# Direct float32 products, in place of three products on high and low operands, for queries, keys and gates of the first block's two mixers

### Which function is being tuned?

```python
def even_layer(h, ...):                 # odd_layer: the same with one kind of heads
    hn = rms_norm(h, norm_g)
    proj = hn @ w_in                    # 1024 x 4096 (+ 4 forget columns): queries, keys, values, gates z
    qa, ka, va, qb, kb, vb, f_logit, z = jnp.split(proj, cuts, axis=-1)
    ...                                 # norms of the heads, rope, attention
    mixed = jnp.concatenate([oa, ob], axis=-1) * jax.nn.silu(z)
    return h + mixed @ w_out

def per_layer_embedding(h, p_i, w_ple, w_gate):
    return h + (p_i @ w_ple) * jax.nn.sigmoid(h @ w_gate)

def first_block(x, ...):
    h = x
    for i in range(2):
        h = even_layer(h, ...) if i == 0 else odd_layer(h, ...)
        h = per_layer_embedding(h, p[i], w_ple[i], w_gate[i])
    return h
```

### What does the change do?

`VALUES = 8` becomes `DIRECT = 32`: all 32 halves of both mixers are plain float32 products on the raw tile and the normed input. High and low parts are kept for the output projection and for the embedding gate; their first two halves are still split beside halves 30 and 31. The split of the normed input goes away on ScalarE and VectorE. A tile is now released after the products of its second half, where it was released as they began.

```diff
-VALUES = 8
+DIRECT = 32
...
 # TensorE, mixer()
                 def dense(h):
                     kind, tile, m, c = halves[h]
-                    if h >= VALUES:
-                        split_products(layer, h - VALUES, ph1["x_hi"], ph1["x_lo"], h == VALUES and wait_split)
-                        return
                     if m == 0:
                         taken["tile"] = take_tile()
                     w = taken["tile"]
                     bank, full = take_bank()
...
                     for kc in range(KC):
                         wait_normed(kc)
-                        mm = pe.matmul(bank[:, 0:COLS], hn[:, kc, m * P:(m + 1) * P],
-                                       w[:, kc * COLS:(kc + 1) * COLS], start=kc == 0, stop=kc == KC - 1)
+                        if kind == "v":
+                            mm = pe.matmul(bank[:, 0:COLS], hn[:, kc, m * P:(m + 1) * P],
+                                           w[:, kc * COLS:(kc + 1) * COLS], start=kc == 0, stop=kc == KC - 1)
+                        else:
+                            mm = pe.matmul(bank[:, 0:SEQ], w[:, kc * COLS + m * P:kc * COLS + (m + 1) * P],
+                                           hn[:, kc, 0:SEQ], start=kc == 0, stop=kc == KC - 1)
...
 # ScalarE, mixer()
-                for kc in range(KC):
-                    act.wait_ge(sem("normed"), b_n + kc + 1)
-                    nc.scalar.activation(ph1["x_hi"][:, kc, :], hn[:, kc, 0:SEQ], ACT.Copy).then_inc(sem("hn_hi_ready"), 1)
...
-                    if h + FIRST_AHEAD >= VALUES:
-                        first_weight(layer, h + FIRST_AHEAD - VALUES)
+                    if h + FIRST_AHEAD >= DIRECT:
+                        first_weight(layer, h + FIRST_AHEAD - DIRECT)
...
 # VectorE, mixer()
-                for kc in range(KC):
-                    dve.wait_ge(sem("hn_hi_ready"), KC * layer + kc + 1)
-                    V.tensor_tensor(ph1["x_lo"][:, kc, :], hn[:, kc, 0:SEQ], ph1["x_hi"][:, kc, :].bitcast(F32),
-                                    ALU.subtract).then_inc(sem("hn_split"), 1)
...
-                    if h + FIRST_AHEAD >= VALUES:
-                        split_low(halves_first[layer], h + FIRST_AHEAD - VALUES, first_half)
+                    if h + FIRST_AHEAD >= DIRECT:
+                        split_low(halves_first[layer], h + FIRST_AHEAD - DIRECT, first_half)
```

More of the change, by code:

```diff
@@ L451, in blend_halves @@
     return halves
-VALUES = 8
+DIRECT = 32
 def first_halves(order, layer):
     name, out = MIXERS[layer]["name"], MIXERS[layer]["out"]
-    halves = [Half(kind, order.index((name, 0, tile)), m, 0, KC, c) for kind, tile, m, c in mixer_halves(layer)[VALUES:]]
+    halves = [Half(kind, order.index((name, 0, tile)), m, 0, KC, c) for kind, tile, m, c in mixer_halves(layer)[DIRECT:]]
     for kind, at in (("out", order.index((out, 0, 0))), ("gate", order.index(("w_gate", layer, 0)))):
@@ L1515, in dense @@
                     bank, full = take_bank()
-                    taken["v"] = (turns.n - 1) % BANKS, (turns.n - 1) // BANKS
+                    if kind == "v":
+                        taken["v"] = (turns.n - 1) % BANKS, (turns.n - 1) // BANKS
                     for kc in range(KC):
                         wait_normed(kc)
-                        mm = pe.matmul(bank[:, 0:COLS], hn[:, kc, m * P:(m + 1) * P],
-                                       w[:, kc * COLS:(kc + 1) * COLS], start=kc == 0, stop=kc == KC - 1)
+                        if kind == "v":
+                            mm = pe.matmul(bank[:, 0:COLS], hn[:, kc, m * P:(m + 1) * P],
[3 more added lines that the diff above has]
+                                           hn[:, kc, 0:SEQ], start=kc == 0, stop=kc == KC - 1)
                         if kc == 0:
@@ L1525, in dense @@
                         release_tile()
-                def wait_split(kc):
-                    pe.wait_ge(sem("hn_split"), KC * layer + kc + 1)
                 def forget():
@@ L2423, in mixer @@
                 first_used[0] = tally("w_used", len(halves_first[layer]) - 1)
-                b_n = tally.seen["normed"] - KC
-                for kc in range(KC):
-                    act.wait_ge(sem("normed"), b_n + kc + 1)
-                    nc.scalar.activation(ph1["x_hi"][:, kc, :], hn[:, kc, 0:SEQ], ACT.Copy).then_inc(sem("hn_hi_ready"), 1)
                 def dense(h):
                     kind, tile, m, c = halves[h]
-                    if h + FIRST_AHEAD >= VALUES:
-                        first_weight(layer, h + FIRST_AHEAD - VALUES)
+                    if h + FIRST_AHEAD >= DIRECT:
+                        first_weight(layer, h + FIRST_AHEAD - DIRECT)
                     bank, free = full_bank()
```

### Where does the old version spend its time?

One profiled execution on the slowest core, in us unless ns is written; L12 is line 12 of the kernel. 1 busy time (PEld: TensorE's weight loads), 2 busy tenths in 40 slices (PEclk: granted clock), 3 DMA queues, 4 the chain that ended last, 5 costly groups with the idle time before them and its releaser, 6 DMA issues.

```text
span 2508.4 us, 44782 instructions
## 1 busy us (share of the span) xinstructions
PE 2323.4 (93%) x18836; PEld 1981.9 (79%) x18836; DVE 1557.3 (62%) x2527; ACT 1010.4 (40%) x1702; POOL 76.5 (3%) x148
## 2 busy tenths in 40 slices
PE   7899888999999998887878999999999999999998
PEld 6679767888888776676766888888888888778997
DVE  6767776755567776767555755557654444576654
ACT  3456345632322447643323532323432322455543
POOL 0000000000001000000000000000000000000000
PEclk9999989999999999988988999999999999999999
DMA  8325523444446321000003344445344444213653
GB/s 292 104 74 179 198 88 109 144 137 149 145 162 212 140 84 51 1 4 3 21 4 118 109 138 148 151 160 187 116 146 154 136 169 151 88 35 111 226 185 135
DMA packets 55927, 311.10 MB, mean 124 GB/s; under 512 B 5936, under 2 KB 9392, under 8 KB 28080
## 3 DMA queue, kind: packets, MB, share of 16 engines
q1 hardware_dynamic: 32944, 224.75, 26.1%
q0 software_dynamic: 20736, 75.51, 9.2%
q10 hardware_dynamic: 2048, 7.98, 0.8%
HBM read 307.16 MB, written 1.05 MB: 123 GB/s over the span
## 4 chain that ended last, share of the span: by engine, by line
PE 72%; DVE 17%; ACT 7%; issue 3%; DMA 1%; DVEq 0%; ACTq 0%; SPq 0%
PE bank L1677 16%; PE bank L1684 16%; PE bank L1680 16%; PE bank L1772 2%; PE bank L1489 2%; PE bank L1492 2%; PE bank L1496 2%; PE bank L1519 1%; DVE one_products L2763 1%; PE bank L1306 1%; PE bank L1313 1%; PE bank L1309 1%; DVE ms L2826 1%; DVE one_w_lo L2859 1%; PE bank L1382 1%
## 5 line engine op out<-in xcount | busy, mean ns | idle before, releaser
L2859 DVE TENSOR_TENSOR w_lo<-ring,w_hi 128x1024 fp32r<-128x1024 f32 (+1 forms) x195 | 232.2, 1192 | 374.9 <-ACT w_hi L2259 374.9
L1677 PE MATMUL bank<-ffn_x_hi,w_hi 128*128 128x512 f32 x984 | 383.0, 389 | 0.0
L1680 PE MATMUL bank<-ffn_x_lo,w_hi 128*128 128x512 f32 x984 | 382.8, 389 | 0.0
L1684 PE MATMUL bank<-ffn_x_hi,w_lo 128*128 128x512 f32 x984 | 382.8, 389 | 0.0
L2259 ACT ACTIVATE w_hi<-ring 128x1024 fp32r<-128x1024 f32 (+1 forms) x195 | 200.2, 1028 | 261.0 <-PE bank L1680 230.0
L2763 DVE SCALAR_TENSOR_TENSOR ms<-mod_rows,c_silu 128x1024 f32<-128x1024 f32 x216 | 263.5, 1220 | 1.9
L1677 PEld LDWEIGHTS bank<-ffn_x_hi,w_hi 128*128 128x128 f32 x984 | 184.7, 188 | 38.9 <-DVE w_lo L2859 0.6
L1684 PEld LDWEIGHTS bank<-ffn_x_hi,w_lo 128*128 128x128 f32 x984 | 184.7, 188 | 38.3
L1680 PEld LDWEIGHTS bank<-ffn_x_lo,w_hi 128*128 128x128 f32 x984 | 184.7, 188 | 38.2
L1677 PE MATMUL bank<-ffn_h_hi,w_hi 128*128 128x512 f32 x484 | 189.1, 391 | 0.0
L1684 PE MATMUL bank<-ffn_h_hi,w_lo 128*128 128x512 f32 x484 | 188.3, 389 | 0.0
(11 more groups left out here) (542 smaller groups left out, 5485.6 us busy)
## 6 DMA issues: line engine op xcount, KB each, us to landing
ring<-in_stream SPq DMA_DIRECT2D x211, 1024.0 KB, 4.9
mod_rows<-in_mod_stream POOLq DMA_DIRECT2D x144, 512.0 KB, 4.0
one_const<-in_one ACTq DMA_DIRECT2D x1, 1665.0 KB, 13.5
mix_const<-in_two ACTq DMA_DIRECT2D x1, 1440.0 KB, 6.4
win_const<-in_win ACTq DMA_DIRECT2D x1, 1216.0 KB, 5.2
x<-in_x SPq DMA_DIRECT2D x4, 256.0 KB, 4.3
c_silu<-in_c SPq DMA_DIRECT2D x1, 1024.0 KB, 10.1
x<-in_x SPq DMA_DIRECT2D x1, 1024.0 KB, 25.3
```

The costliest lines, as they stand in the source:

```text
L1677: mm = pe.matmul(bank[:, 0:tok], w_high, hi, start=k == 0, stop=False)
L1680: mm = pe.matmul(bank[:, 0:tok], w_high, lo, start=False, stop=False)
L1684: mm = pe.matmul(bank[:, 0:tok], w_low, hi, start=False, stop=last)
L2859: V.tensor_tensor(low[:, 0:h.nk, :], raw_half(h), high[:, 0:h.nk, :].bitcast(F32), ALU.subtract).then_inc(sem("w_split"), 1)
```

### How fast was the old version?

| | before |
|---|---|
| median of three runs | 2511.28 us |
| profiled execution, its own time | 2510.24 us |
| its span | 2508.4 us |
| TensorE matmul (PE) busy | 2323.4 us (93%) |
| VectorE (DVE) busy | 1557.3 us (62%) |
| ScalarE (ACT) busy | 1010.4 us (40%) |
| chain that ended last | PE 72%, DVE 17%, ACT 7% |
| one low half of a weight tile, L2859 one_w_lo | 80 times, mean 1224 ns |

### What happened to the run time?

The edit saved 0.95% of the run time.

The changed kernel takes 2484.32 us in the middle of its runs (2483.63 to 2485.53), the kernel before 2511.96 us beside it; the ratio is 0.9905, with a 95% interval of 0.9887 to 0.9922. That is about 24 us less by the ratio, 28 us by the medians. The profiled execution took 2484.31 us, its span 2482.5 us. All of it comes by the end of the second mixer: the first product of its embedding stage (L1564 before, L1563 after) starts at 422.52 us before and at 394.24 us after, 28.3 us earlier in two profiled executions whose spans differ by 25.9 us.

The account below looks back on a forecast made before the run. The prediction took a nearly full TensorE, held up by short waits on VectorE, to bound the two mixers. Entry -9, stretches -1 and clock -2 summed to -12 us: 2499 us, 8 times in 10 between 2478 and 2521 us.

Parts of the forecast that it names:

- Short waits on VectorE, which makes the low weights: Two mixers: nearly full TensorE is held up by short waits on VectorE, which makes low weight halves between norms and softmaxes.
- TensorE's own list gets 33 us longer: Both mixers, 24 halves each: a direct half takes 3.57 us against 2.88 us split, adding 48 x 0.69 = 33 us.
- The gaps take up the extra work, 7 us of idle remain: Four later stretches: 32 us of extra work mostly fall into 40 us of TensorE idle; about 7 us remain.
- The stretches together come out near -1 us: Four later stretches of the mixers: with extra work mostly in the gaps, their time together changes by about -1 us.
- the clock gives 2 us: Same four stretches: the granted clock of 0.88 to 0.95 may rise a little when gaps close; 2 us allowed.
- The entry, 9 us: First mixer, halves 8 and 10: without waits for low weights the queue of head steps moves forward by about 9 us.
- The other side, 2535 us with all gaps kept: Softmax and norm gaps stay, all 33 us land on the path, less 9 at the entry: 2535 us; slower, chance 0.21.

### Why was the prediction right in direction and too small in size?

The forecast was 2499 us, 12 us less than before, within 2478 to 2521 us. Measured were 2484.32 us, a ratio of 0.9905 (0.9887 to 0.9922) to the kernel before, or about 24 us less.

**The main cause.** The change took 24 weight splits per mixer out of the queues of ScalarE and VectorE. Each split was a copy of 1.05 us on ScalarE, made in the attention after the exponentials of a softmax, and a subtraction of 1.23 us on VectorE that had to wait for it, made ahead of the norms and rope that the next unit of attention needs. With this work, and the split of the input, put back into the changed kernel and read by nobody, it took 2511.95 us, 1.0025 of the kernel before: more than the whole gain was gone, about 30 us (1.0025 - 0.9905 = 1.20%). The work without VectorE's wait for ScalarE cost 13 us of this (ratio 0.9956), the wait without the work 11 us (0.9949).

Three stretches were compared in every kernel: the attention of the first mixer, the values and heads of the second, and its attention, 264.65 us together before and 245.28 us after. Both together cost 25.2 us there where the parts cost 6.3 and 7.3. With both, TensorE idles 22.5 us (270.48 - 247.96) and is busy 11 us longer with the same products than in the changed kernel; with one alone it idles 13 to 14 us and is busy at most 2.6 us longer. So of the 11.6 us that only the pair costs, some 7.6 us are busy time of TensorE, at a granted clock of 0.93 and 0.94 in the attention against 0.96 to 1.00 with one alone. How the pair brings this about was not taken apart further.

**Short waits on VectorE, which makes the low weights: the engine was right, the step was another.** The prediction saw TensorE held up by the low weights. In the three stretches before, it waited for them once, for 0.8 us (another 7.1 us stood at the entry of the first mixer); 18.5 us it waited for the queries and keys that VectorE normalizes ahead of the rope products. The splits cost by where they stand in VectorE's and ScalarE's queues, ahead of those steps. That the change took the right work away, and not only the wait that was named, is in part luck.

**TensorE's own list gets 33 us longer: the size was right, the price smaller.** The prediction took 3.57 us for a direct half against 2.88 us for a split one; the trace after has 3.55. But with the three products left as they were, on one pair of weight parts that is split once in each mixer, the kernel took 2472.38 us (ratio 0.9866, 0.9831 to 0.9901), so the longer list costs about 10 us of the 33, with intervals of the two ratios that overlap. TensorE idles 16.1 us in the three stretches of that kernel, where it idles 8.5 us in the changed one.

**The gaps take up the extra work, 7 us of idle remain: right in the main.** TensorE's idle time in the three stretches fell from 36.1 to 8.5 us. The prediction counted a fourth stretch, from half 10 of the first mixer to its first unit of attention, in which 3.1 us remain (31.77 busy of 34.83 us), so 11.5 in all.

**The stretches together come out near -1 us, and the clock gives 2 us: these are the terms that were far too small.** The prediction set the gaps against longer products at the clock of before and allowed 2 us for the clock. In TensorE's account of the three stretches the idle time fell by 27.6 us and the 40 halves in them got 40 x 0.69 = 27.6 us longer, which would cancel; yet the stretches shrank by 19.4 us. TensorE's busy time rose by 8.2 us and not by 27.6, and most of this difference of 19.4 us is the granted clock, which rose from 0.93, 0.95 and 0.89 to 0.98, 0.96 and 1.00. Estimated from the clocks alone it is 13 to 16 us: over the whole length the shares lost before were 0.07 x 101.74 + 0.05 x 70.80 + 0.11 x 92.11 = 20.8 us, after 4.9 us; over TensorE's busy time alone they were 17.7 and 4.7 us. What makes up the rest is not shown.

**But the clock is not a cause that could have been bought alone.** In the kernel before, with the gaps filled by products that nobody reads, the clock in these stretches rose to 0.95, 0.98 and 0.94, and the time went down by only 0.19% (0.05 to 0.32%), some 5 us, though the filling products took time of their own. While the splits are in the loop, TensorE goes on waiting for VectorE, 7.4 us before rope products in the second mixer's attention in that kernel. Once they are gone TensorE sets the pace: in the first mixer's attention it is busy 92.51 of 93.28 us. Nor did the longer products hold the clock up: with the three products left as they were and one split of a weight half in each mixer it was 1.00, 0.97 and 1.00.

**The entry, 9 us: seen in the trace, not all kept.** TensorE no longer waits 4.96 us before the first query half of the first mixer, and the first unit of attention starts 9.0 us earlier. Of this, 2.1 us belong to the two profiled executions and not to the change: the first value products started 0.7 us earlier and took 7.14 us instead of 8.58. With direct products for the first four query and key halves of the first mixer alone the kernel was faster by 0.20% (0.01 to 0.38%), about 5 us, so what the entry is worth at the end is not settled between nearly none and 10 us.

**The other side, 2535 us with all gaps kept.** This was the case in which the gaps belong to the norms and softmaxes themselves and stay. They did not stay: 8.5 of 36.1 us are left. With splits that nobody reads, TensorE idled 22.5 us there, and the direct products took 2511.95 us.

### What carries over to other kernels?

Work that prepares operands a step ahead looks free when its engine is 60% busy. Ask where it stands in the engine's queue: between two steps of a loop that goes round several engines it lengthens the loop, and a hand-over between two engines inside it can cost again (here 11 us alone, 30 us with the work). When such work goes away and TensorE becomes the one that sets the pace, price its list at the clock it will then be granted and not at the one of before; and when the idle time and the added work cancel in the sum, look at the busy time for what a low clock hides. Before a wait in one trace is priced, see how long it was in other executions.

### What did the runs show of the hardware?

TensorE's granted clock was lower where it had idled, after one gap of several us and after a few shorter ones. Windows of the kernel before (first three rows) and after (last two): stretch and length, busy time of PE, PEld, DVE, ACT and POOL, PEclk (granted share of the full clock), DMA share, GB/s.

```profile
50.00:60.00 10.00, 6.07 (x34) 6.07 (x35) 9.27 (x16) 2.73 (x5) 1.05 (x2) 0.66 0.67 202
120.00:130.00 10.00, 7.25 (x39) 5.70 (x39) 6.77 (x12) 5.54 (x14) 0.00 (x0) 0.83 0.09 13
350.00:360.00 10.00, 6.70 (x24) 4.67 (x25) 8.23 (x15) 2.31 (x5) 0.00 (x0) 0.66 0.07 11
```

```profile
50.00:60.00 10.00, 9.70 (x44) 7.86 (x43) 7.27 (x15) 1.78 (x4) 0.78 (x2) 1.00 0.66 227
60.00:70.00 10.00, 8.98 (x37) 6.58 (x36) 5.03 (x8) 2.43 (x5) 0.28 (x1) 1.00 0.49 159
```

The first slice holds most of TensorE's wait of 4.96 us for the first split weights and was granted 0.66 of the full clock; if a slice is a mean of stretches at 1.2 and 2.4 GHz, this is two thirds of it at the lower level. The third holds one wait of 3.5 us, the second three waits of 0.6 to 1.2 us. The slices after were granted 1.00 though TensorE still idled up to 1.0 us of 10. The Trainium skill, "TensorE: Matmul & The Clock Gate", section "HAM oscillation — how this bites in real kernels", tells of a kernel in which the wait for DMA between two groups of products sent the clock back to its lower level, group after group. The trace agrees in kind, but TensorE waited here mostly for VectorE, and in the first mixer's attention, granted 0.93, no wait was longer than 2.3 us.
